# First experts: the third down block as plain fp32 from the weight buffer, and 16 weight halves dealt anew to three split buffers

## The chip, the cores and the metric

One core of one Trainium2 chip runs the whole program: one launch, batch 1, 256 tokens, fp32 in and out. The metric is the device time of that core in microseconds (us), as a median over runs.

## The reference, cut to what matters

The reference is two model blocks one after the other. The change is in the mixture of experts of the first block alone: 8 experts, the two best for each token, and in each expert a gated product of three weights.

```python
def swiglu(x, w1, w3, w2):
    return (jax.nn.silu(x @ w1) * (x @ w3)) @ w2

def moe_swiglu(x, w_router, b_router, w1, w3, w2):
    ...
    for e in range(N_EXPERTS):
        y = y + dense_gate[:, e:e + 1].astype(x.dtype) * swiglu(xt, w1[e], w3[e], w2[e])
    return y.reshape(bsz, seq, d)
```

The model width is 1024, and the width of an expert is 1408, which is 11 blocks of 128. `w1` and `w3` are 1024 x 1408, and `w2` is 1408 x 1024, all in fp32.

## The kernel before, in words

**Tiling.** The experts run one after the other in a hardware loop of 8 turns (`Fori(0, EXPERTS)`). Each expert works on up to 128 gathered tokens. Its width of 1408 is cut into three blocks of 4, 4 and 3 times 128 columns (`FF_BLOCKS`). For block b the kernel multiplies by a gate piece `g<b>` and an up piece `u<b>`, forms the hidden values `h<b>` on VectorE, transposes them on TensorE (`t<b>`) and multiplies by the down piece `d<b>`. All three down pieces add into the same two PSUM banks, 4 and 5. So an expert has nine weight units, in the order of `M1_STREAM`: g0, u0, g1, u1, d0, g2, u2, d1, d2.

**Weights.** SyncE (SP) loads a unit from HBM with one DMA, 2 MB for blocks 0 and 1 and 1.5 MB for block 2, into a ring of three slots (`RING = 3`, `slot(u)`; `sb_ring` in the trace). d2 of one expert and g1 of the next use the same slot. SP walks its list in order: before the load of unit j it waits (in the loop of the `sync` block) until the unit three places ahead has been read.

**Split.** The products aim at full fp32 precision with faster matmuls on rounded operands (fp32r). A weight unit is cut into two halves a and b. For half i, ScalarE copies the half to a rounded tile `wh` (`split_high`, line 1564), and VectorE subtracts that from the half and stores the rest in `wl` (`split_low`, line 1569). There are three such pairs of buffers (`SPLITS = 3`), and half i uses pair i modulo 3. TensorE then makes three matmuls for each product (`three`): high by high, low by high, high by low. An expert has 18 halves: numbers 0 and 1 are g0, 2 and 3 are u0, 4 and 5 are g1, 6 and 7 are u1, 8 and 9 are d0, 10 and 11 are g2, 12 and 13 are u2, 14 and 15 are d1, 16 and 17 are d2. The activations are split in the same way: `hth` and `htl` are the high and low parts of the transposed hidden values (ScalarE line 1670, VectorE line 1768), `xeh` and `xel` those of the gathered tokens (lines 1653 and 1740).

**Waits.** `split_high` waits on TensorE's count for the half that last used the same pair of buffers, so half 15 waits for half 12 (u2a), and halves 0, 1 and 2 of the next expert wait for halves 15, 16 and 17 (d1b, d2a, d2b).

**Order.** Each engine's order is written out by hand in `moe1_tensor`, `moe1_scalar` and `moe1_vector`. Every step has a name in `M1_PE`, `M1_ACT` or `M1_DVE`, and `at(...)` turns a name into a semaphore count. The places that matter here are these.

- TensorE: g0, then the four matmuls that add the expert before into the output (`combine_tensor`, plain fp32, 128x512), u0, g1, t0, u1, d0, g2, t1, u2, then `seltrans_tensor` and `dispatch_tensor` (they gather the tokens of the next expert), t2 (waits for h2 of VectorE), d1, d2.
- ScalarE, at the end of a turn: halves 9 to 14, `silu(2)`, `turned(1)`, halves 15 and 16, the copies after the dispatch, `turned(2)`, half 17. At the start of the next: halves 0, 1, 2, `outputs()` (waits for d2), halves 3 and 4, `silu(0)`, halves 5 to 8.
- VectorE, at the end of a turn: the low halves 11 to 14, `turned(1)`, low half 15, `hidden(2)` (which makes h2, line 1763), low half 16, the low parts of the gathered tokens, `turned(2)`, low half 17.
- SP: the loop of `expert_load`, with one wait ahead of each load.

```python
            act.wait_ge(sem("m1_pe"), at(M1_PE, it, M1_HALVES[i - SPLITS], 1 if i < SPLITS else 0))
            act.activation(wh[i % SPLITS][:, 0:half_size(i)], half_raw(i), ACT.Copy).then_inc(sem("m1_high"), 1)
```

Of the kernel before, what the change touches and what calls it, by code (L numbers as in the profile page):

```python
# [16 lines left out]
F32 = mybir.dt.float32  # L17
# [8 lines left out]
SEQ, D = 256, 1024  # L26
# [50 lines left out]
def program(nc, I, out, upto="all"):  # L77
    ctx = ExitStack()
    with ctx:
# [1429 lines left out]
        def seltrans_tensor(pe, step, b):  # L1509
            for h in range(HALVES):  # L1510
# [14 lines left out]
        sw = Carver(split, 0, SPLIT)  # L1525
        xeh, xel = sw(DC, P), sw(DC, P)
        hth, htl = sw(2, 4, P), sw(2, 4, P)
        wh = [sw(HALF) for _ in range(SPLITS)]
        wl = [sw(HALF) for _ in range(SPLITS)]

        M1_PE = Order(3, ["g0a", "g0b", "c0", "c1", "c2", "c3", "u0a", "u0b", "g1a", "g1b", "t0", "u1a", "u1b", "d0a", "d0b",
                          "g2a", "g2b", "t1", "u2a", "u2b", "st", "x0", "x1", "t2", "d1a", "d1b", "d2a", "d2b"])
        M1_ACT = Order(2, ["y0", "y1", "s0", "s1", "th0", "s2", "th1", "st", "xh0", "xh1", "th2"])
        M1_DVE = Order(6, ["c0", "c1", "c2", "c3", "h0", "tl0", "sg0", "sg1", "s0", "s1", "h1", "tl1", "h2", "xl0", "xl1", "tl2"])
        M1_STREAM = ["g0", "u0", "g1", "u1", "d0", "g2", "u2", "d1", "d2"]
        M1_HALVES = [s + ab for s in M1_STREAM for ab in "ab"]
        NH = len(M1_HALVES)
        PE1, ACT1, DVE1 = len(M1_PE.names), len(M1_ACT.names), len(M1_DVE.names)  # L1540

# [17 lines left out]
        def split_high(act, it, i):  # L1559

            if i % 2 == 0:
                unit_ready_it(act, U_MOE1 + i // 2, it, UNITS_EXPERT)
            act.wait_ge(sem("m1_pe"), at(M1_PE, it, M1_HALVES[i - SPLITS], 1 if i < SPLITS else 0))
            act.activation(wh[i % SPLITS][:, 0:half_size(i)], half_raw(i), ACT.Copy).then_inc(sem("m1_high"), 1)  # L1564

        def split_low(v, it, i):

            v.wait_ge(sem("m1_high"), it * NH + (i + 1))
            v.tensor_tensor(wl[i % SPLITS][:, 0:half_size(i)], half_raw(i), wh[i % SPLITS][:, 0:half_size(i)].bitcast(F32),  # L1569
                            ALU.subtract).then_inc(sem("m1_split"), 1)  # L1570

        def moe1_tensor(pe):
# [8 lines left out]
            pe.drain().then_inc(step, 1)  # L1581
            pe.wait_ge(dved, 4)
            dispatch_tensor(pe, step, xres, 2, 3)
            with pe.Fori(0, EXPERTS) as it:
                def three(o, ah, al, i, cols, first, last):

                    h, l = wh[i % SPLITS][:, cols], wl[i % SPLITS][:, cols]
# [35 lines left out]

                pe.wait_ge(dved, at(M1_DVE, it, "tl2", 1))
# [15 lines left out]
                pe.wait_ge(dved, at(M1_DVE, it, "tl1"))  # L1640
                turn(2, bank[7])
                down(1)
                down(2)
            pe.wait_ge(actd, M1_ACT.first + EXPERTS * ACT1 + 2)
            combine_tensor(pe, step)

        def moe1_scalar(act):
# [8 lines left out]
                for i in range(2):  # L1656
                    act.activation(e_out[:, 512 * i:512 * i + 512], bank[4 + i][:, :], ACT.Copy).then_inc(step, 1)
            for i in range(2):
                act.wait_ge(ped, 1 + i + 1)
                gathered(i)  # L1660
            with act.Fori(0, EXPERTS) as it:
                def silu(b):
                    n = FF_BLOCKS[b] * P
                    act.wait_ge(ped, at(M1_PE, it, f"g{b}b"))
                    act.wait_ge(dved, at(M1_DVE, it, f"h{(b - 2) % 3}", 1 if b < 2 else 0))
                    act.activation(e_silu[b % 2][:, 0:n], bank[2 * (b % 2)][:, 0:n], ACT.Silu).then_inc(step, 1)

# [50 lines left out]
        def moe1_vector(v):  # L1718
# [28 lines left out]
            with v.Fori(0, EXPERTS) as it:  # L1747
# [589 lines left out]
        def _(sp):  # L2337
# [5 lines left out]
            def dense(u, first):  # L2343

                load(u, I["w_dense"][DENSE_AT[first] + u - first])

            def released(u):

                if u < 0:
# [365 lines left out]
```

## Time and profile before

| what | value |
|---|---|
| median of 3 runs | 1888.09 us (1887.85 to 1892.72) |
| span of the profiled execution, first to last instruction | 1885.6 us |
| mean granted TensorE clock over the span | 0.914 |
| TensorE busy in the span | 1613.8 us (86%) |
| VectorE, ScalarE busy | 1103.5 us (59%), 700.6 us (37%) |
| loop of the first experts in the span | about 741 to 1177 us |
| moved by DMA | 442.82 MB, mean 235 GB/s |

The trace comes from one execution. Its own time is shown as the span alone, which is 2.5 us under the median of the runs; that difference is what lies around the span. Names such as L1564 are lines of the kernel. All helpers for matmuls record line 215, so matmuls are told apart by their tiles: `sb_split` holds the split weights and activations, `sb_ring` the weight slots, `sb_work` the rest. A plain fp32 matmul shows as two records, a rounded one as one record.

### The profile page before, as it was taken

To read this page: it belongs to the slowest core of one execution; us is meant where nothing else is said; L and a number is where in the kernel's file an instruction comes from. 1 tells how busy PE (TensorE), PEld (TensorE's weight loads), DVE (VectorE), ACT (ScalarE), POOL (GpSimd) and SP (SyncE) were. 2 spreads that over 40 slices of the span, in tenths; PEclk is the share of its full clock that TensorE was granted. 3 is DMA by queue.
4 is the path that set the end of the run, shared out by engine and by line. 5 is a ranking of instruction groups with operands and counts; after the bars stand their busy time and mean duration, and the time that the engine had idled before them with its cause. 6 is when DMAs were issued, how large, how long until landed. Compare 5 with 4: busy or idle time off the path is not lost.

```text
span 1885.6 us, 25406 instructions
## 1 busy us (share of the span) xinstructions
PE 1613.8 (86%) x9980; PEld 1187.4 (63%) x9980; DVE 1103.5 (59%) x1621; ACT 700.6 (37%) x920; POOL 133.3 (7%) x79
## 2 busy tenths in 40 slices
PE   5896976999774486999999999497699999999995
PEld 5896845898673365888888888386444343443434
DVE  6946646999848755888888887765321212112136
ACT  4443104444320133777677776241112121211222
POOL 5540000000015400000000000000000000000000
PEclk9888987999875596999999999798799999999998
DMA  8321013544530042888888888173299999999950
GB/s 324 135 90 46 3 45 119 192 177 160 231 112 1 0 179 84 306 326 318 305 312 328 332 316 326 40 318 129 110 408 425 422 423 426 421 424 423 423 213 23
DMA packets 36217, 442.82 MB, mean 235 GB/s; under 512 B 5296, under 2 KB 5680, under 8 KB 8624
## 3 DMA queue, kind: packets, MB, share of 16 engines
q1 hardware_dynamic: 33264, 433.58, 58.3%
q10 hardware_dynamic: 2880, 8.23, 1.2%
q8 instruction: 51, 0.84, 0.2%
q14 instruction: 22, 0.18, 0.0%
HBM read 440.74 MB, written 1.05 MB: 234 GB/s over the span
## 4 chain that ended last, share of the span: by engine, by line
PE 54%; DVE 6%; ACT 1%; issue 0%; DVEq 0%; ACTq 0%
PE psum L215 53%; DVE sb_split L1569 1%; ACT sb_split L1564 1%; DVE sb_work L1972 1%; DVE sb_small L290 1%; PE psum L1608 1%; PE psum L1511 0%; PE psum L1858 0%; DVE sb_ring_r L260 0%; DVE sb_xres L1808 0%; DVE sb_work L349 0%; DVEq L211 0%; PE psum L331 0%; DVE sb_work L313 0%; DVE sb_xres L310 0%
## 5 line engine op out<-in xcount | busy, mean ns | idle before, releaser
L215 PE MATMUL psum<-sb_work 64*64 64x64 f32 (+11 forms) x3472 | 444.2, 374 | 96.1 <-POOL sb_work L1428 40.3
L215 PEld LDWEIGHTS psum<-sb_work 128*64 128x64 f32 (+5 forms) x3472 | 254.3, 169 | 266.2 <-issue 187.2
L215 PE MATMUL psum<-sb_split 128*128 128x512 f32 (+1 forms) x1680 | 376.8, 383 | 8.0 <-DVE sb_split L1569 8.0
L215 PEld LDWEIGHTS psum<-sb_split 128*128 128x128 f32 x1680 | 309.7, 189 | 65.6 <-DVE sb_split L1569 11.2
L1569 DVE TENSOR_TENSOR sb_split<-sb_ring,sb_split 128x2048 fp32r<-128x2048 f32 (+1 forms) x144 | 302.5, 2111 | 75.2 <-ACT sb_split L1564 74.3
L1564 ACT ACTIVATE sb_split<-sb_ring 128x2048 fp32r<-128x2048 f32 (+1 forms) x144 | 253.8, 1774 | 116.5 <-PE psum L215 106.7
L215 PE MATMUL psum<-sb_ring,sb_work 128*64 128x512 f32 (+1 forms) x848 | 207.9, 597 | 2.9 <-ACT sb_work L1881 1.3
L215 PEld LDWEIGHTS psum<-sb_ring,sb_work 128*64 128x64 f32 (+1 forms) x848 | 69.2, 143 | 135.9 <-issue 134.8
L215 PE MATMUL psum<-sb_xT_r,sb_ring_r 128*128 128x256 f32 x512 | 146.9, 287 | 0.0
L1970 DVE TENSOR_TENSOR sb_work<-sb_work,psum 128x512 f32<-128x512 f32 x16 | 11.0, 687 | 188.2 <-ACT sb_work L1891 188.2
L1891 ACT ACT_TABLE_LOAD x16 | 20.5, 1283 | 264.2 <-PE psum L215 264.2
L1802 DVE TENSOR_TENSOR sb_work<-sb_work,psum 128x512 f32<-128x512 f32 x104 | 69.9, 685 | 72.1 <-PE psum L215 72.1
L215 PEld LDWEIGHTS psum<-sb_xT_r,sb_ring_r 128*128 128x128 f32 x512 | 100.4, 196 | 0.2
L215 PE MATMUL psum<-sb_gx_r,sb_gw_r 128*128 128x256 f32 x384 | 76.5, 300 | 26.3 <-POOL sb_ring_r L434 14.3
L1952 DVE TENSOR_TENSOR sb_work<-sb_consts,sb_work 128x128 f32<-128x128 f32 x66 | 16.1, 286 | 115.7 <-PE psum L215 115.6
L215 PEld LDWEIGHTS psum<-sb_gx_r,sb_gw_r 128*128 128x128 f32 x384 | 65.6, 209 | 26.8 <-issue 26.8
L215 PE MATMUL psum<-sb_xT_r,sb_lnp_r 128*128 128x256 f32 x224 | 65.5, 292 | 10.8 <-DVE sb_ring_r L1068 10.4
L1068 DVE TENSOR_TENSOR sb_ring_r<-sb_ring,sb_lnp_r 128x1024 fp32r<-128x1024 f32 x44 | 53.6, 1222 | 21.2 <-ACT sb_lnp_r L1018 20.5
L215 PE MATMUL psum<-sb_ffn_r,sb_lnp_r 128*128 128x256 f32 x224 | 64.4, 287 | 0.0
L727 DVE SCALAR_TENSOR_TENSOR sb_work<-sb_work,sb_small 128x256 f32<-128x256 f32 x72 | 62.5, 869 | 2.6
L434 POOL TENSOR_TENSOR sb_ring_r<-sb_ring,sb_gw_r 128x1024 fp32r<-128x1024 f32 x24 | 60.7, 2529 | 46.2 <-ACT sb_gw_r L430 46.2
L1018 ACT ACTIVATE sb_lnp_r<-sb_ring 128x1024 fp32r<-128x1024 f32 x44 | 46.2, 1054 | 40.2 <-PE psum L215 16.4
(386 smaller groups left out, 2337.3 us busy)
## 6 DMA issues: line engine op xcount, KB each, us to landing
sb_ring<-moe_wide SPq DMA_DIRECT2D x48, 2048.0 KB, 8.2
sb_ring<-moe_up SPq DMA_DIRECT2D x48, 2048.0 KB, 11.5
sb_work<-moe_down SPq DMA_DIRECT2D x32, 2048.0 KB, 10.5
sb_ring<-w_dense SPq DMA_DIRECT2D x25, 2048.0 KB, 8.0
sb_ring<-moe_last SPq DMA_DIRECT2D x24, 1536.0 KB, 6.7
sb_work<-moe_up SPq DMA_DIRECT2D x16, 2048.0 KB, 13.1
sb_ring<-ffn_wide SPq DMA_DIRECT2D x12, 2048.0 KB, 8.3
sb_ring<-ffn_last SPq DMA_DIRECT2D x6, 1536.0 KB, 6.7
```

What stands on the lines that cost most here:

```text
L215: return nc.tensor.matmul(o, lhsT, rhs, start=start, stop=stop, **kw)
L290: ins = v.bn_stats(stats[:, h, j, :], y[:, h, 512 * j:512 * j + 512])
L434: eng.tensor_tensor(gd_piece(ring_r, s), gd_piece(ring, s), gd_buffer(s).bitcast(F32), ALU.subtract)\
L727: ins = v.scalar_tensor_tensor(acc, raw[:, c, k:k + SEQ], conv_w[:, c, k:k + 1], acc, ALU.mult, ALU.add)
L1018: act.activation(ff_buffer(s), ff_piece(ring, s), ACT.Copy).then_inc(sem("ffn_high"), 1)
L1068: v.tensor_tensor(ff_piece(ring_r, s), ff_piece(ring, s), ff_buffer(s).bitcast(F32), ALU.subtract)\
L1564: act.activation(wh[i % SPLITS][:, 0:half_size(i)], half_raw(i), ACT.Copy).then_inc(sem("m1_high"), 1)
L1569: v.tensor_tensor(wl[i % SPLITS][:, 0:half_size(i)], half_raw(i), wh[i % SPLITS][:, 0:half_size(i)].bitcast(F32), ALU.subtract).then_inc(s ...
L1608: ins = pe.transpose(o[:, c * P:(c + 1) * P], e_hid[:, c * P:(c + 1) * P], ident)
L1802: return v.tensor_tensor(y, y, combine_bank(i), ALU.add)
L1891: act.activation(e_silu[0], bank[0][:, :], ACT.Silu).then_inc(step, 1)
L1972: v.tensor_copy(e_hidT[:, :, :], bank3(2)).then_inc(step, 1)
```

## The change

The third down block d2 is no longer split. The hidden values of block 2 are copied once from PSUM as plain fp32 (`hid_plain`, a view of the tile `e_hidT`), and TensorE multiplies them by the weight unit as it lies in the ring slot (`down_plain`), 3 blocks by 2 halves of 512 columns, as six plain fp32 matmuls in place of eighteen rounded ones.

- ScalarE drops the high halves 16 and 17, VectorE drops the low halves 16 and 17 and the low part of the hidden values of block 2.
- The 16 halves left are dealt to the three pairs of buffers by `SPLIT_HOME = [0, 1, 2] * 5 + [1]`. Halves 0 to 14 stay where they were; half 15 goes to pair 1 in place of pair 0, so it waits for half 13 (u2b). Of the next expert half 0 waits for half 12 (u2a), half 1 for half 15 (d1b), half 2 for half 14 (d1a).
- The slot of d2 is released by TensorE's step `d2` and no longer by VectorE's last split; SP waits for that ahead of the load of g1 of the next expert.
- The first counts of `m1_pe` are shifted so that waits that look back a turn stay positive.

```diff
+        hid_plain = e_hidT[:, 0:FF_BLOCKS[2], :]
...
-        M1_DVE = Order(6, ["c0", "c1", "c2", "c3", "h0", "tl0", "sg0", "sg1", "s0", "s1", "h1", "tl1", "h2", "xl0", "xl1", "tl2"])
-        M1_STREAM = ["g0", "u0", "g1", "u1", "d0", "g2", "u2", "d1", "d2"]
+        M1_DVE = Order(6, ["c0", "c1", "c2", "c3", "h0", "tl0", "sg0", "sg1", "s0", "s1", "h1", "tl1", "h2", "xl0", "xl1"])
+        M1_STREAM = ["g0", "u0", "g1", "u1", "d0", "g2", "u2", "d1"]
...
+        SPLIT_HOME = [0, 1, 2] * 5 + [1]
+        SPLIT_BEFORE = [max(j for j in range(-len(SPLIT_HOME), i) if SPLIT_HOME[j] == SPLIT_HOME[i]) for i in range(len(SPLIT_HOME))]
...
-            act.wait_ge(sem("m1_pe"), at(M1_PE, it, M1_HALVES[i - SPLITS], 1 if i < SPLITS else 0))
-            act.activation(wh[i % SPLITS][:, 0:half_size(i)], half_raw(i), ACT.Copy).then_inc(sem("m1_high"), 1)
+            act.wait_ge(sem("m1_pe"), at(M1_PE, it, M1_HALVES[SPLIT_BEFORE[i]], 1 if SPLIT_BEFORE[i] < 0 else 0))
+            act.activation(wh[SPLIT_HOME[i]][:, 0:half_size(i)], half_raw(i), ACT.Copy).then_inc(sem("m1_high"), 1)
...
+                def down_plain():
+                    unit_ready_it(pe, U_MOE1 + 8, it, UNITS_EXPERT)
+                    pe.wait_ge(actd, at(M1_ACT, it, "th2"))
+                    w = slot(U_MOE1 + 8).rearrange("p (c n) -> p c n", c=UNIT // D)
+                    for c in range(FF_BLOCKS[2]):
+                        for n in range(2):
+                            ins = mm(bank[4 + n][:, :], hid_plain[:, c, :], w[:, c, 512 * n:512 * n + 512],
+                                     False, c == FF_BLOCKS[2] - 1)
+                    ins.then_inc(step, 1)
...
-                down(2)
+                down_plain()
...
-                    act.activation(hth[:, b % 2, 0:FF_BLOCKS[b], :], bank3(6 if b == 0 else 7)[:, 0:FF_BLOCKS[b], :], ACT.Copy)\
+                    o = hid_plain if b == 2 else hth[:, b % 2, 0:FF_BLOCKS[b], :]
+                    act.activation(o, bank3(6 if b == 0 else 7)[:, 0:FF_BLOCKS[b], :], ACT.Copy)\
...
-                high(15, 16)
+                high(15)
...
-                high(17)
...
-                low(16)
...
-                turned(2)
-                low(17)
...
+            def expert_unit_read(e, i):
+
+                if i == UNITS_EXPERT - 1:
+                    sp.wait_ge(sem("m1_pe"), at(M1_PE, e, "d2"))
+                else:
+                    sp.wait_ge(sem("m1_split"), e * NH + 2 * (i + 1))
...
-                        sp.wait_ge(sem("m1_split"), it * NH + 2 * (j - RING + 1))
+                        if j < RING:
+                            expert_unit_read(it - 1, UNITS_EXPERT + j - RING)
+                        else:
+                            expert_unit_read(it, j - RING)
```

How the instructions move, at three places. First TensorE at the end of a turn, from the second half of d1 (`psum<-sb_split`) over d2 to the end of the loop, before:

```order
L215 MATMUL psum<-sb_split 128x512 [waits m1_split]
L215 MATMUL psum<-sb_split 128x512 x11
L1612 REGISTER_ALU
L1593 REGISTER_ALU [waits m1_dve]
L215 MATMUL psum<-sb_split 128x512 [waits m1_split]
L215 MATMUL psum<-sb_split 128x512 x11
L1593 REGISTER_ALU
L215 MATMUL psum<-sb_split 128x512 [waits m1_split]
L215 MATMUL psum<-sb_split 128x512 x5
L1584 REGISTER_ALU
```

and after:

```order
L215 MATMUL psum<-sb_split 128x512 [waits m1_split]
L215 MATMUL psum<-sb_split 128x512 x11
L202 ISA
L1631 REGISTER_ALU [waits unit_loaded0]
L215 MATMUL psum<-sb_ring,sb_work 128x512 [waits m1_act]
L215 MATMUL psum<-sb_ring,sb_work 128x512 x5
L1589 REGISTER_ALU
```

The 12 and 6 matmuls on split operands have become 6 that read the ring slot and `sb_work`, behind a wait for the load and for ScalarE.

Second, ScalarE from the copy of half 14 (the first row) to the end of the turn, where the copies of 128x2048 from `sb_ring` are the halves, before:

```order
L1564 ACTIVATE sb_split<-sb_ring 128x2048 [waits m1_pe]
L1665 REGISTER_ALU [waits m1_pe]
L1666 ACTIVATE sb_work<-psum 128x384 [waits m1_dve]
L1669 REGISTER_ALU
L1670 ACTIVATE sb_split<-psum 128x512 [waits m1_pe]
L1563 REGISTER_ALU
L1564 ACTIVATE sb_split<-sb_ring 128x2048 [waits m1_pe]
L202 REGISTER_ALU
L1563 REGISTER_ALU [waits unit_loaded0]
L1564 ACTIVATE sb_split<-sb_ring 128x2048 [waits m1_pe]
L1688 REGISTER_ALU
L1689 ACTIVATE sb_work<-psum 128x256 [waits m1_pe]
```

and after:

```order
L1568 ACTIVATE sb_split<-sb_ring 128x2048 [waits m1_pe]
L1680 REGISTER_ALU [waits m1_pe]
L1681 ACTIVATE sb_work<-psum 128x384 [waits m1_dve]
L1684 REGISTER_ALU
L1686 ACTIVATE sb_split<-psum 128x512 [waits m1_pe]
L1567 REGISTER_ALU
L1568 ACTIVATE sb_split<-sb_ring 128x2048 [waits m1_pe]
L1704 REGISTER_ALU
L1705 ACTIVATE sb_work<-psum 128x256 [waits m1_pe]
```

Half 16 is gone behind half 15. Half 15 stands where it stood, behind `silu(2)` and `turned(1)`; the count of `m1_pe` that it waits for is the one that the table gives (u2b in place of u2a).

Third, VectorE from the low half 15 (the first row) on, before:

```order
L1569 TENSOR_TENSOR sb_split<-sb_ring,sb_split 128x2048 [waits m1_high]
L1759 REGISTER_ALU
L1760 REGISTER_ALU [waits m1_act]
L1762 REGISTER_ALU [waits m1_pe]
L1763 TENSOR_TENSOR sb_work<-sb_work,psum 128x384 [waits m1_pe]
L1568 REGISTER_ALU
L1569 TENSOR_TENSOR sb_split<-sb_ring,sb_split 128x2048 [waits m1_high]
L1791 REGISTER_ALU
L1740 TENSOR_TENSOR sb_split<-psum,sb_split 128x512 [waits m1_act]
```

and after:

```order
L1574 TENSOR_TENSOR sb_split<-sb_ring,sb_split 128x2048 [waits m1_high]
L1774 REGISTER_ALU
L1775 REGISTER_ALU [waits m1_act]
L1777 REGISTER_ALU [waits m1_pe]
L1778 TENSOR_TENSOR sb_work<-sb_work,psum 128x384 [waits m1_pe]
L1805 REGISTER_ALU
L1755 TENSOR_TENSOR sb_split<-psum,sb_split 128x512 [waits m1_act]
```

The low half 16 is gone; `hidden(2)` (128x384) still stands behind the low half 15.

## Rows read from the trace of the kernel before

**Rows 1.** Page; loop: length, PE, PEld, DVE, ACT, POOL busy, clock, DMA share, GB/s.

```profile
span 1885.6 us, 25406 instructions
...
741.00:1176.70 435.70, 433.93 (x2104) 362.34 (x2104) 358.82 (x271) 308.44 (x245) 0.00 (x0) 0.99 0.84 315
```

**Rows 2.** Who waited for whom, in the expert loop: total us, times, longest.

```profile
PEld psum L215 <- DVE sb_split L1569: 11.2, 8, 6.4
```

**Rows 3.** Timeline, TensorE weight loads and matmuls around the combine of one expert.

```profile
911.26 0.41 PEld L215 LDWEIGHTS psum<-sb_work 128*128 128x128 f32 x2
...
914.92 10.63 PEld L215 LDWEIGHTS psum<-sb_split 128*128 128x128 f32 x47 [0.24 <-issue]
```

**Rows 4.** Timeline, ScalarE's copies of halves 5, 8, 12 and 13, same expert.

```profile
917.85 1.92 ACT L1564 ACTIVATE sb_split<-sb_ring 128x2048 fp32r<-128x2048 f32 x1 [2.34 <-PE psum L215]
...
926.01 1.92 ACT L1564 ACTIVATE sb_split<-sb_ring 128x2048 fp32r<-128x2048 f32 x1 [0.80 <-PE psum L215]
...
937.38 1.49 ACT L1564 ACTIVATE sb_split<-sb_ring 128x1536 fp32r<-128x1536 f32 x1 [1.23 <-PE psum L215]
...
939.49 1.49 ACT L1564 ACTIVATE sb_split<-sb_ring 128x1536 fp32r<-128x1536 f32 x1 [0.61 <-PE psum L215]
```

**Rows 5.** Timeline, the end of the same expert: u1 to g2; u2; half 15; h2; t2; d1 and d2.

```profile
926.17 15.37 PE L215 MATMUL psum<-sb_split 128*128 128x512 f32 x72
...
941.73 4.42 PE L215 MATMUL psum<-sb_split 128*128 128x384 f32 x24
...
944.90 3.71 ACT L1564 ACTIVATE sb_split<-sb_ring 128x2048 fp32r<-128x2048 f32 x2
...
947.00 2.28 DVE L1569 TENSOR_TENSOR sb_split<-sb_ring,sb_split 128x2048 fp32r<-128x2048 f32 x1
...
949.20 0.55 DVE L1763 TENSOR_TENSOR sb_work<-sb_work,psum 128x384 f32<-128x384 f32 x1
...
949.79 0.31 PEld L1608 LDWEIGHTS psum<-sb_consts,sb_work 128*128 128x128 f32 x3
...
950.10 9.80 PE L215 MATMUL psum<-sb_split 128*128 128x512 f32 x42
```

**Rows 6.** Timeline, into the next expert: VectorE's part of half 0, then g0.

```profile
957.81 2.29 DVE L1569 TENSOR_TENSOR sb_split<-sb_ring,sb_split 128x2048 fp32r<-128x2048 f32 x1 [2.35 <-ACT sb_split L1564]
...
960.15 2.12 PE L215 MATMUL psum<-sb_split 128*128 128x512 f32 x8 [0.25 <-DVE sb_split L1569]
```

**Rows 7.** Timeline of SP, loads of g1 and u1; DMA view, landing time of g1, then of d0.

```profile
901.41 0.33 SPq L2341 DMA_DIRECT2D sb_ring<-moe_wide  x1
...
908.85 0.33 SPq L2341 DMA_DIRECT2D sb_ring<-moe_wide  x1
...
sb_ring<-moe_wide SPq DMA_DIRECT2D x1, 2048.0 KB, 8.2
...
sb_ring<-moe_wide SPq DMA_DIRECT2D x1, 2048.0 KB, 10.0
```

**Rows 8.** DMA view at the program's start: the first and the second load of 2 MB.

```profile
sb_ring<-w_dense SPq DMA_DIRECT2D x1, 2048.0 KB, 9.5
...
sb_ring<-w_dense SPq DMA_DIRECT2D x1, 2048.0 KB, 13.9
```

**Rows 9.** Timeline, the same expert's start: g0, then ScalarE's table load and silu 0.

```profile
905.91 5.73 PE L215 MATMUL psum<-sb_split 128*128 128x512 f32 x24 [0.25 <-DVE sb_split L1569]
...
913.61 1.28 ACT L1666 ACT_TABLE_LOAD   x1
...
914.90 0.60 ACT L1666 ACTIVATE sb_work<-psum 128x512 f32<-128x512 f32 x1
```

**Rows 10.** Timeline, matmuls of the second experts, two 64-column tiles side by side.

```profile
1384.13 7.09 PE L215 MATMUL psum<-sb_ring,sb_work 128*64 128x512 f32 x32
```

**Rows 11.** Timeline, TensorE behind idle time: first g0 of the loop, last combine behind it.

```profile
740.87 8.26 PE L215 MATMUL psum<-sb_split 128*128 128x512 f32 x24 [6.23 <-DVE sb_split L1569]
...
1178.14 3.70 PE L215 MATMUL psum<-sb_work 128*128 128x512 f32 x8 [1.18 <-ACT sb_work L1657]
```

More of the change, by code:

```diff
@@ L1527, in program @@
         hth, htl = sw(2, 4, P), sw(2, 4, P)
+        hid_plain = e_hidT[:, 0:FF_BLOCKS[2], :]
         wh = [sw(HALF) for _ in range(SPLITS)]
         wl = [sw(HALF) for _ in range(SPLITS)]
-        M1_PE = Order(3, ["g0a", "g0b", "c0", "c1", "c2", "c3", "u0a", "u0b", "g1a", "g1b", "t0", "u1a", "u1b", "d0a", "d0b",
-                          "g2a", "g2b", "t1", "u2a", "u2b", "st", "x0", "x1", "t2", "d1a", "d1b", "d2a", "d2b"])
+        M1_PE = Order(11, ["g0a", "g0b", "c0", "c1", "c2", "c3", "u0a", "u0b", "g1a", "g1b", "t0", "u1a", "u1b", "d0a", "d0b",
+                          "g2a", "g2b", "t1", "u2a", "u2b", "st", "x0", "x1", "t2", "d1a", "d1b", "d2"])
         M1_ACT = Order(2, ["y0", "y1", "s0", "s1", "th0", "s2", "th1", "st", "xh0", "xh1", "th2"])
-        M1_DVE = Order(6, ["c0", "c1", "c2", "c3", "h0", "tl0", "sg0", "sg1", "s0", "s1", "h1", "tl1", "h2", "xl0", "xl1", "tl2"])
-        M1_STREAM = ["g0", "u0", "g1", "u1", "d0", "g2", "u2", "d1", "d2"]
+        M1_DVE = Order(6, ["c0", "c1", "c2", "c3", "h0", "tl0", "sg0", "sg1", "s0", "s1", "h1", "tl1", "h2", "xl0", "xl1"])
+        M1_STREAM = ["g0", "u0", "g1", "u1", "d0", "g2", "u2", "d1"]
         M1_HALVES = [s + ab for s in M1_STREAM for ab in "ab"]
+        SPLIT_HOME = [0, 1, 2] * 5 + [1]
+        SPLIT_BEFORE = [max(j for j in range(-len(SPLIT_HOME), i) if SPLIT_HOME[j] == SPLIT_HOME[i]) for i in range(len(SPLIT_HOME))]
         NH = len(M1_HALVES)
@@ L1562, in split_high @@
                 unit_ready_it(act, U_MOE1 + i // 2, it, UNITS_EXPERT)
-            act.wait_ge(sem("m1_pe"), at(M1_PE, it, M1_HALVES[i - SPLITS], 1 if i < SPLITS else 0))
-            act.activation(wh[i % SPLITS][:, 0:half_size(i)], half_raw(i), ACT.Copy).then_inc(sem("m1_high"), 1)
+            act.wait_ge(sem("m1_pe"), at(M1_PE, it, M1_HALVES[SPLIT_BEFORE[i]], 1 if SPLIT_BEFORE[i] < 0 else 0))
+            act.activation(wh[SPLIT_HOME[i]][:, 0:half_size(i)], half_raw(i), ACT.Copy).then_inc(sem("m1_high"), 1)
         def split_low(v, it, i):
             v.wait_ge(sem("m1_high"), it * NH + (i + 1))
-            v.tensor_tensor(wl[i % SPLITS][:, 0:half_size(i)], half_raw(i), wh[i % SPLITS][:, 0:half_size(i)].bitcast(F32),
+            home = SPLIT_HOME[i]
+            v.tensor_tensor(wl[home][:, 0:half_size(i)], half_raw(i), wh[home][:, 0:half_size(i)].bitcast(F32),
                             ALU.subtract).then_inc(sem("m1_split"), 1)
@@ L1580, in moe1_tensor @@
             step, actd, dved = sem("m1_pe"), sem("m1_act"), sem("m1_dve")
-            pe.drain().then_inc(step, 1)
+            pe.drain().then_inc(step, M1_PE.first - 2)
             pe.wait_ge(dved, 4)
@@ L1585, in three @@
                 def three(o, ah, al, i, cols, first, last):
-                    h, l = wh[i % SPLITS][:, cols], wl[i % SPLITS][:, cols]
+                    h, l = wh[SPLIT_HOME[i]][:, cols], wl[SPLIT_HOME[i]][:, cols]
                     mm(o, ah, h, first, False)
@@ L1620, in down @@
                                             slice(D * c + 512 * n, D * c + 512 * n + 512),
-                                            b == 0 and cc == 0, b == 2 and cc == FF_BLOCKS[2] - 1)
+                                            b == 0 and cc == 0, False)
                         ins.then_inc(step, 1)
-                pe.wait_ge(dved, at(M1_DVE, it, "tl2", 1))
+                def down_plain():
[7 more added lines that the diff above has]
+                    ins.then_inc(step, 1)
+                pe.wait_ge(dved, at(M1_DVE, it, "xl1", 1))
                 up("g0", bank[0])
@@ L1658, in moe1_scalar @@
             for i in range(2):
-                act.wait_ge(ped, 1 + i + 1)
+                act.wait_ge(ped, M1_PE.first - 2 + i + 1)
                 gathered(i)
@@ L1676, in moe1_scalar @@
                 high(0, 1, 2)
-                act.wait_ge(ped, at(M1_PE, it, "d2b", 1))
+                act.wait_ge(ped, at(M1_PE, it, "d2", 1))
                 outputs()
@@ L2363, in released @@
                 elif u < U_WIN2:
-                    sp.wait_ge(sem("m1_split"), 2 * (u - U_MOE1 + 1))
+                    e, i = divmod(u - U_MOE1, UNITS_EXPERT)
+                    expert_unit_read(e, i)
                 elif u < U_WOUT2:
@@ L2407, in expert_load @@
                 def expert_load(e, j):
-                    s = M1_STREAM[j]
+                    s = (M1_STREAM + ["d2"])[j]
                     if s in WIDE:
```

## The prediction

> **What bounds the kernel now.** I read the page first, for the span, and then the stretches view for the loop of the first experts, since the change touches nothing else [rows 1]. The loop takes 435.7 us, TensorE is busy for 433.9 of them at a granted clock of 0.99, VectorE for 359 and ScalarE for 308. So the loop is bound by TensorE: work that leaves the other two engines is worth something only where TensorE waits for it, and a wait that is added on TensorE's path is paid in full. The view of waits shows how little TensorE waits now: its weight loads wait 11.2 us for the low halves, 6.4 of it once, at the loop's start [rows 2]. The other seven waits hold 4.8 us, one at each turn of the loop. Last I read the timeline of one expert, for paces and for the order of events where the wait of half 15 changes [rows 3 to 6].
>
> **Paces.** ScalarE's copies of halves 5 and 8 each start when TensorE has finished a half, three halves apart: 926.01 - 917.85 = 8.16 us, 2.72 a half of 12 rounded matmuls of 512 columns, 0.2267 each [rows 4]. Halves 12 and 13, one half of 384 columns apart, give 2.11 us [rows 4]. For plain fp32 of 128x512 there is the combine, with the same tile shapes as the new product. Its eight records and one rounded matmul lie between 911.26 and 914.92 [rows 3]: 3.66 - 0.23 = 3.43 us, 0.429 a record, two records a matmul.
>
> **1. d2 itself.** Eighteen rounded matmuls go: 18 x 0.2267 = 4.08 us. Six plain ones come, 12 records: 12 x 0.429 = 5.15 us. TensorE does 1.07 us more in each expert, and nothing covers it, as it is the bound: 8 x 1.07 = +8.6 us. The bounds: the combine reads `sb_work` and not the ring; if the ring slot cost no more than the 7.09 / 32 = 0.22 us a record of the second experts, where two tiles of 64 columns lie side by side [rows 10], d2 would take 2.66 us; above, I allow 5% on 5.15. I take the combine, whose matmuls have the same shape.
> The Trainium skill, "TensorE: Matmul & The Clock Gate", section "Back-to-back issue gap", gives an isolated matmul N/2.4 + 2.5 ns at full clock, 215.8 ns for 512 columns. By that the 18 would be 3.88 us, this term (an estimate from that page) 10.1 in place of 8.6, and the sum 1.5 us higher. The rows say 226.7 ns, and I go by them.
>
> **2. What ScalarE and VectorE drop.** ScalarE drops two copies and VectorE three subtractions in each expert. They worked beside TensorE, so this is worth nothing in itself.
>
> **3. The wait at g0.** Half 0 of the next expert waited for d1b. Now it waits for u2a, long done. Without a wait g0 would have started 42 x 0.2267 = 9.52 us behind d1, at 959.62, and it started at 960.15 [rows 5, 6]: 0.53 us. The bounds are the 0.25 us on the matmul row [rows 6] and 4.8 / 7 = 0.69 on the weight loads [rows 2]. With the change half 0 is split while d1 runs. Half 1 waits for d1b, and its copy and subtraction (1.92 and 2.29 us, as for other halves [rows 4, 6]) fit into the 5.15 us of d2. The wait goes: 7 x 0.53 = -3.7 us.
>
> **4. Half 15 waits longer, and h2 stands behind it.** This is the term on which my forecast rests. Before, half 15 waited for u2a, which was over, and ScalarE copied it from 944.90. VectorE subtracted from 947.00 to 949.28, then `hidden(2)` ran from 949.20 to 949.75, and TensorE's t2 started at 949.79 [rows 5], right behind it and right behind the dispatch: no slack. Now half 15 waits for u2b. u2 starts at 941.73 [rows 5] and has two halves of 2.11, so it ends at 945.95. From the end of a TensorE half to ScalarE's start take 0.33 us: g2a ended at 926.17 + 48 x 0.2267 + 2.11 = 939.16, and half 13 started at 939.49 [rows 4, 5]. So the copy of half 15 runs from 946.28 to 948.20, VectorE from 948.23 to 950.51, `hidden(2)` until 950.98, and t2 starts at 951.02 in place of 949.79. TensorE stands for 1.23 us with nothing to do, as d1, d2 and the next g0 stand behind t2 in its order. Queued behind half 15 on ScalarE are the copies after the dispatch and `turned(2)`; they are not needed before d2. In all 8 experts: 8 x 1.23 = +9.8 us. The bounds: 0, if ScalarE finds u2b done; 1.5 us, if h2 and the transposes react 0.3 slower. The rows give 1.2, since ScalarE is free at 944.90 and u2b is 1 us away.
>
> **5. Loads.** SP's wait ahead of the load of g1 is now for d2 on TensorE. Let E be the end of d2. Before, g1 was asked for at 901.41, 4.5 us ahead of g0 at 905.91 [rows 7, 9]; now at about E + 0.5 (0.33 as for ScalarE, and the hand to SP). It lands 8.2 us later [rows 7], at E + 8.7. ScalarE copies half 4 until 10.6, loads its table and does `silu(0)` (1.28 and 0.60 [rows 9]) until 12.5, copies half 5 until 14.4; VectorE is done at 16.7. TensorE wants half 5 at E + 5.44 (g0) + 3.43 (combine) + 5.44 (u0) + 2.72 (g1a) = E + 17.03. It fits by 0.3 us. u1 was asked for at 908.85 [rows 7]; it is queued behind g1 on SP and now follows at once. I price this at nothing, with 0 and 1.5 us an expert as bounds (first rival). Behind the loop the later release costs nothing: a norm stands ahead of the first use of the load that follows.
>
> **Sum.** 8.6 + 9.8 - 3.7 = +14.7 us. On the profiled execution that is a span of 1885.6 + 14.7 = 1900.3; the median of the runs lies 2.5 above its span, so I forecast 1888.1 + 14.7 = **1902.8 us**. A turn of the loop would take 1.77 us longer. About 0.3%, 5.7 us, is what a measurement of this kernel can tell from no change.
>
> **Rivals.**
> *g1 comes late.* Price: a load that had another ahead of it landed after 10.0 us in place of 8.2 [rows 7]. If u1 directly behind g1 takes as much from it, half 5 is ready at E + 18.5, 1.5 us late, in 7 turns: +10.5 us, 1913.3 us. It decides from a landing time of 8.5 us on. For it: the two now go out together. Against it: at the program's start loads queued together landed one after the other, at 9.5 and 13.9 us [rows 8], so the first didn't share with those behind it. Chance 0.10.
> *The wait of half 15 is hidden.* Terms 1 and 3 alone: 8.6 - 3.7 = +4.9, 1893.0 us, no measurable change. It needs u2b to be over when ScalarE gets there. The rows leave 946.28 - 944.90 = 1.4 us between ScalarE's being free and that moment. Chance 0.09.
> *d2 gets cheaper: not slower.* Place: the 12 records of `down_plain`; price: 0.22 us a record in place of 0.429 [rows 10], so 2.66 us for d2 and 8 x (2.66 - 4.08) = -11.4 us. It decides from 0.34 us a record down, where d2 costs what it did. With terms 3 and 4 this is -11.4 - 3.7 + 9.8 = -5.3, 1882.8 us, and 1873.0 without term 4. Against it: in those rows each matmul fills half the columns, here it fills all 128. Chance 0.03, of which 0.02 is faster by over 0.3%.
> *The clock falls.* If TensorE came back at its low level after each new stand at t2: the first g0 of the loop, behind 6.23 us of idleness, took 8.26 us in place of 5.73 [rows 9, 11], 2.5 us more, 8 times: +20 us on top, 1923 us. Against it: behind 1.18 us of idleness the last combine took 3.70 us for eight records, full pace [rows 11], and the new stand is as long as that. The Trainium skill, same page, section "A second HAM failure mode: psum-queue depth-cycling", says that frequent short stops between groups of matmuls bring the clock down; by that rule this would be the case. The trace is against it for a stop each turn of this length: the loop has one now and keeps 0.99. Chance 0.04.
>
> **How the numbers follow.** My forecast has 0.74 and spans 1897 to 1907 by the bounds of terms 3 and 4 and a part of the loads. The range 1895 to 1912 takes in all of it and half of the late g1. Slower by over 0.3% (above 1893.8): 0.74 + 0.10 + 0.04 = 0.88. Within 0.3%: 0.09 + 0.01 = 0.10. Faster: 0.02.
>
> **What would show it.** In the profile after: the six matmuls on `sb_ring` and `sb_work` in the loop at 0.43 us a record; t2's weight loads waiting about 1.2 us for `hidden(2)` in each expert; half 15 idle on ScalarE until u2b ends; no wait of g0 for a low half; g1 landing in under 8.5 us, with no wait of g1b; a turn of 56.0 us in place of 960.15 - 905.91 = 54.24 [rows 6, 9]. I am wrong if t2 doesn't wait, if a record on the ring takes much less than 0.43 us, or if the matmuls of g1 or t0 wait for VectorE.

## The result and the profile after

The changed kernel is slower: 1906.42 us (median of 4 runs, 1904.77 to 1909.3) against 1889.80 us before (4 runs). The ratio is 1.0086, 95% interval 1.0073 to 1.0099. I had forecast 1902.8 us, 14.7 over the kernel before; it is 16.6. The profiled execution is 17.4 us longer (before: 1885.6).

```profile
span 1903.0 us, 25229 instructions
```

To see how much of that is the loop, I measure in each trace from the start of the first combine in the loop to the start of the combine behind the loop. These are the first, sixth and seventh combines and the last one, in the timeline of TensorE after.

```profile
750.20 3.59 PE L215 MATMUL psum<-sb_work 128*128 128x512 f32 x8
...
1030.02 3.59 PE L215 MATMUL psum<-sb_work 128*128 128x512 f32 x8
...
1085.98 3.59 PE L215 MATMUL psum<-sb_work 128*128 128x512 f32 x8
...
1193.76 3.70 PE L215 MATMUL psum<-sb_work 128*128 128x512 f32 x8 [1.18 <-ACT sb_work L1672]
```

A turn takes 1085.98 - 1030.02 = 55.96 us; I had said 56.0. From first to last it is 443.56 us, against 429.17 before (748.97 to 1178.14, [rows 11] for the end; the first combine before is the line below): **+14.4 us in the loop**. The other 3.0 us of this trace lie outside: 1.2 ahead of the first combine and 1.8 behind the start of the last.

```profile
748.97 3.59 PE L215 MATMUL psum<-sb_work 128*128 128x512 f32 x8
```

The view of waits of the loop, after (total us, times, longest), has a line that was not there before.

```profile
PEld psum L1613 <- DVE sb_work L1778: 9.5, 8, 1.2
...
PEld psum L215 <- DVE sb_split L1574: 8.1, 8, 6.4
```

TensorE waits for h2 (L1778) in all eight experts, 1.2 us each. The wait for low halves, 11.2 us in [rows 2], is 8.1, of which 6.4 is the loop's start as before; the rest are the 0.24 us that the weight-load row always shows behind a plain matmul, and the matmul row shows none.

The timeline from u2 of one expert to g0 of the next, after. These rows answer to [rows 5, 6].

```profile
948.30 4.44 PE L215 MATMUL psum<-sb_split 128*128 128x384 f32 x24
...
952.78 1.91 ACT L1568 ACTIVATE sb_split<-sb_ring 128x2048 fp32r<-128x2048 f32 x1 [1.12 <-PE psum L215]
...
954.72 2.29 DVE L1574 TENSOR_TENSOR sb_split<-sb_ring,sb_split 128x2048 fp32r<-128x2048 f32 x1 [1.00 <-ACT sb_split L1568]
...
956.93 0.55 DVE L1778 TENSOR_TENSOR sb_work<-sb_work,psum 128x384 f32<-128x384 f32 x1
...
957.53 0.31 PEld L1613 LDWEIGHTS psum<-sb_consts,sb_work 128*128 128x128 f32 x3 [1.19 <-DVE sb_work L1778]
```

Half 15 now starts 952.78 - 948.30 = 4.48 us behind the start of u2 (before: 944.90 - 941.73 = 3.17), and ScalarE stands for 1.12 us ahead of it. The copy, the low half and `hidden(2)` follow without a gap, and t2 is 1.19 us late. Then comes d2 (here one expert earlier).

```profile
901.87 5.74 PE L215 MATMUL psum<-sb_split 128*128 128x512 f32 x24
...
903.96 1.92 ACT L1568 ACTIVATE sb_split<-sb_ring 128x2048 fp32r<-128x2048 f32 x1
...
907.45 5.31 PE L215 MATMUL psum<-sb_ring,sb_work 128*128 128x512 f32 x12
907.65 3.72 ACT L1568 ACTIVATE sb_split<-sb_ring 128x2048 fp32r<-128x2048 f32 x2 [1.77 <-PE psum L215]
...
909.59 4.49 DVE L1574 TENSOR_TENSOR sb_split<-sb_ring,sb_split 128x2048 fp32r<-128x2048 f32 x2 [1.39 <-ACT sb_split L1568]
...
912.20 6.05 PE L215 MATMUL psum<-sb_split 128*128 128x512 f32 x24
```

The twelve records of the plain d2 take from 907.45 to about 912.6: 0.43 us each. Half 0 is copied under d1, from 903.96. Half 1 waits for d1b and is ready at 911.9, in time. g0 starts without a wait: its row has no idle time ahead of it.

### The profile page after: what moved, and what is told of

The parts are those of the page before. It is cut to its first block, busy times and chain, and to the rows that moved or that the text cites. A ratio compares the mean times of both kernels' runs of the same rounds, so it can differ in the third digit from the quotient of the medians.

```text
span 1903.0 us, 25229 instructions
## 1 busy us (share of the span) xinstructions
PE 1621.2 (85%) x9932; PEld 1179.2 (62%) x9932; DVE 1073.8 (56%) x1597; ACT 679.8 (36%) x904; POOL 133.3 (7%) x79
## 4 chain that ended last, share of the span: by engine, by line
PE 54%; DVE 5%; issue 1%; ACT 1%; DVEq 0%; ACTq 0%; PEldq 0%
PE psum L215 53%; ACT sb_split L1568 1%; PE psum L1613 1%; DVE sb_work L1984 1%; DVE sb_small L290 1%; PE psum L1870 0%; DVE sb_ring_r L260 0%; PE psum L1511 0%; DVE sb_xres L1820 0%; DVE sb_work L349 0%; DVE sb_work L1778 0%; DVEq L211 0%; PE psum L331 0%; DVE sb_work L313 0%; DVE sb_split L1574 0%
## 5 line engine op out<-in xcount | busy, mean ns | idle before, releaser
L215 PE MATMUL psum<-sb_split 128*128 128x512 f32 (+1 forms) x1536 | 346.4, 384 | 6.2 <-DVE sb_split L1574 6.2
L1574 DVE TENSOR_TENSOR sb_split<-sb_ring,sb_split 128x2048 fp32r<-128x2048 f32 (+1 forms) x128 | 274.4, 2157 | 114.0 <-ACT sb_split L1568 113.8
L215 PEld LDWEIGHTS psum<-sb_split 128*128 128x128 f32 x1536 | 283.7, 189 | 58.4 <-DVE sb_split L1574 8.1
L1568 ACT ACTIVATE sb_split<-sb_ring 128x2048 fp32r<-128x2048 f32 (+1 forms) x128 | 230.9, 1810 | 125.6 <-PE psum L215 88.3
L215 PE MATMUL psum<-sb_ring,sb_work 128*64 128x512 f32 (+1 forms) x944 | 250.2, 596 | 2.6 <-ACT sb_work L1893 1.3
L215 PEld LDWEIGHTS psum<-sb_ring,sb_work 128*64 128x64 f32 (+1 forms) x944 | 87.4, 147 | 155.3 <-issue 153.6
```

The lines of the kernel that those rows point to most:

```text
L215: return nc.tensor.matmul(o, lhsT, rhs, start=start, stop=stop, **kw)
L1568: act.activation(wh[SPLIT_HOME[i]][:, 0:half_size(i)], half_raw(i), ACT.Copy).then_inc(sem("m1_high"), 1)
L1574: v.tensor_tensor(wl[home][:, 0:half_size(i)], half_raw(i), wh[home][:, 0:half_size(i)].bitcast(F32), ALU.subtract).then_inc(sem("m1_split ...
```

## The experiments

The theory: three terms, d2 itself (+), the wait of t2 for h2 (+), the wait of g0 gone (-), and nothing else. The loop, from combine to combine as above, is the finer measure, because it leaves out what varies outside. It comes from one profiled execution of each kernel, and the ratio from all its runs, each set beside runs of the kernel before that were made with it. Against the kernel before:

| run | loop, us | against before | ratio of the times, 95% interval |
|---|---|---|---|
| before | 429.17 | | |
| changed kernel | 443.56 | +14.4 | 1.0086 (1.0073 to 1.0099) |
| e1_home0 | 440.86 | +11.7 | 1.0045 (1.0028 to 1.0063) |
| e1_again (one run) | 435.62 | +6.5 | |
| e2_h2_first | 433.73 | +4.6 | 1.0023 (1.0014 to 1.0032) |
| e3_before_wait | 438.61 | +9.4 | 1.0044 (1.0031 to 1.0057) |
| e4_d2_twice | 484.83 | +55.7 | 1.0299 (1.0284 to 1.0314) |
| e5_g1_later | 461.09 | +31.9 | 1.0176 (1.0160 to 1.0192) |
| e6_quarters | 429.77 | +0.6 | 0.9984 (0.9975 to 0.9993) |
| e7_home0_h2_first | 433.92 | +4.8 | 1.0021 (1.0012 to 1.0030) |
| e8_quarters_h2_first | 428.72 | -0.5 | 0.9978 (0.9968 to 0.9987) |
| e9_quarters_both | 424.81 | -4.4 | 0.9972 (0.9960 to 0.9983) |

**e1_home0: half 15 back to waiting for u2a.**

```diff
-        SPLIT_HOME = [0, 1, 2] * 5 + [1]
+        SPLIT_HOME = [0, 1, 2] * 5 + [0]
```

> The changed kernel, but half 15 goes to pair 0, so it waits for u2a again. Theory (three terms: d2 itself +1.07 us, the wait of t2 for hidden(2) +1.2, the wait at g0 gone -0.5, in each expert): t2 no longer waits, and half 0 of the next expert, which now waits for d1b, is ready 4.6 us behind it and is covered by the 5.15 us of d2, so g0 doesn't wait either. A turn of 54.8 us in place of 55.96, about +5 us against the kernel before (ratio 1.0025, up to 1.004 if what lies outside the loop stays as in the first comparison). Rival A (the wait of half 15 is not what delays t2, the plain block costs all of it): no gain, ratio 1.0086. Rival B (one wait takes the place of the other): t2 is on time, but g0 waits again by 0.5 us or more, ratio 1.005 or above.

It met none of the three. The loop is 11.7 us longer than before, where the theory gives 4.9, and g0 did not wait again. One of the seven full turns took 54.73 us, as the theory says, the others 55.07 to 56.63. This was one of the slower executions of e1 (1902.95 us; its median is 1899.95, between 1895.36 and 1905.96). The timeline of a long turn, and the landing time of its load of d1:

```profile
950.95 1.92 ACT L1568 ACTIVATE sb_split<-sb_ring 128x2048 fp32r<-128x2048 f32 x1 [3.07 <-DMA sb_ring<-moe_wide]
...
953.62 1.91 ACT L1568 ACTIVATE sb_split<-sb_ring 128x2048 fp32r<-128x2048 f32 x1
...
955.71 2.28 DVE L1574 TENSOR_TENSOR sb_split<-sb_ring,sb_split 128x2048 fp32r<-128x2048 f32 x1
...
957.91 0.55 DVE L1778 TENSOR_TENSOR sb_work<-sb_work,psum 128x384 f32<-128x384 f32 x1
...
958.51 0.31 PEld L1613 LDWEIGHTS psum<-sb_consts,sb_work 128*128 128x128 f32 x3 [1.86 <-DVE sb_work L1778]
...
sb_ring<-moe_wide SPq DMA_DIRECT2D x1, 2048.0 KB, 9.8
```

Half 14 (the first half of d1) waits 3.07 us for its load, which landed after 9.8 us and not about 8.0. Half 15 stands behind half 14, and `hidden(2)` behind half 15. So it is the same chain, pulled at another end: TensorE waits 1.86 us for h2, which has nothing to do with d1. Over the eight experts of this trace t2 is late by what half 14's wait has over 1.2 us. In the changed kernel's trace half 14 waits 1.2 to 1.7 us for its DMA, and half 15 then waits 0.8 to 1.2 us more for u2b, so there it doesn't show. The kernel before has no room either: its half 14 waits 0.9 to 1.3 us.

**e2_h2_first: in the changed kernel, `hidden(2)` ahead of low half 15.**

```diff
                 turned(1)
+                hidden(2)
                 low(15)
-                hidden(2)
```

> The changed kernel, with hidden(2) ahead of low half 15 in VectorE's order; half 15 still waits for u2b. Theory: what TensorE waits for at t2 is hidden(2) alone, so t2 starts right behind the dispatch, and half 15 is split as late as now, 3 us before d1b needs it. A turn of 54.8 us, ratio to the kernel before 1.0025 to 1.004. Rival A (t2 waits for something else that the late half 15 delays, such as ScalarE's copies): t2 still starts about 1 us late, ratio 1.0086. Rival B (low half 15 becomes late for d1b): a new wait of TensorE in d1, ratio in between.

As the theory says. The second, third and last combine of this trace, with the d2 between the first two of these:

```profile
803.63 3.59 PE L215 MATMUL psum<-sb_work 128*128 128x512 f32 x8
...
847.72 5.31 PE L215 MATMUL psum<-sb_ring,sb_work 128*128 128x512 f32 x12
858.36 3.59 PE L215 MATMUL psum<-sb_work 128*128 128x512 f32 x8
...
1182.61 3.70 PE L215 MATMUL psum<-sb_work 128*128 128x512 f32 x8 [1.18 <-ACT sb_work L1672]
```

A turn is 858.36 - 803.63 = 54.73 us, and t2 no longer waits. The difference to the changed kernel is 443.56 - 433.73 = 9.8 us, 1.23 an expert: the whole of the second term goes with two lines in another order, while half 15 still waits for u2b. Two loads of d1 landed late in this trace as well (9.8 and 9.9 us), and their turns took 54.73 and 54.74.

**e3_before_wait: the kernel before, with the longer wait alone.**

```diff
-            act.wait_ge(sem("m1_pe"), at(M1_PE, it, M1_HALVES[i - SPLITS], 1 if i < SPLITS else 0))
+            act.wait_ge(sem("m1_pe"), at(M1_PE, it, M1_HALVES[13 if i == 15 else i - SPLITS], 1 if i < SPLITS else 0))
```

> The kernel before, with all 18 halves, and one edit: half 15 waits for u2b (and so for u2a too). Theory: the longer wait alone puts hidden(2) 1.2 us later and t2 with it; a turn of 55.4 us in place of 54.24, +9.8 us, ratio 1.005. The wait of g0 stays as before. Rival A (the wait costs only together with the plain block, or is hidden): ratio 1.000. Rival B (half 16 behind half 15 on ScalarE, and the copies behind it, come late as well): more than 1.2 us a turn, ratio above 1.006.

The loop is 9.4 us longer (forecast 9.8). Its waits:

```profile
PEld psum L1608 <- DVE sb_work L1763: 9.5, 8, 1.2
```

The same line as in the changed kernel, with all 18 halves in place. So the term is that of the wait, and needs nothing of the plain block. The copies behind half 15 added nothing to it (rival B).

**e4_d2_twice: the six plain matmuls issued twice.**

```diff
-                    for c in range(FF_BLOCKS[2]):
-                        for n in range(2):
...
+                    for r in range(2):
+                        for c in range(FF_BLOCKS[2]):
+                            for n in range(2):
```

> The changed kernel with the six plain matmuls of d2 issued twice, which leaves a wrong sum: the third down block is added twice. Theory: all of it lies on TensorE's path at 0.429 us a record, 12 records more in each expert, 5.15 us, 8 x 5.15 = +41 us against the changed kernel, +58 against the kernel before, ratio 1.030; the turn takes 61.1 us. Rival (the plain block is partly covered by a wait that is there anyway, so that the first six were cheaper than they look): ratio still 1.030 here, but then the changed kernel's own excess isn't 1.07 a turn; or the records on the ring slow down when more of them run (a ring slot read by TensorE and written beside it by a DMA): above 1.031.

The loop is 484.83 - 443.56 = 41.3 us longer than the changed kernel's. Of that 0.6 is one turn in which a load of d1 that took 9.7 us held t2; the six other full turns are 5.06 to 5.11 us longer each. The row in its timeline has twice the records and the same pace, 10.46 - 5.31 = 5.15 us more.

```profile
796.43 10.46 PE L215 MATMUL psum<-sb_ring,sb_work 128*128 128x512 f32 x24
```

So the block is paid in full, and a record that reads the ring slot takes the 0.43 us of one that reads `sb_work`.

**e7_home0_h2_first: both edits, of e1 and e2.**

> The changed kernel with both edits: half 15 waits for u2a (pair 0), and hidden(2) stands ahead of low half 15. Theory: in the first experiment t2 still waited in those experts where the load of d1 landed late (9.6 us in place of 8.0), because half 14, half 15 and hidden(2) form one chain behind that load; with hidden(2) ahead of low half 15 this is cut, so a late d1 costs nothing: a turn of 54.75 us throughout, +4.6 us in the loop, ratio 1.0025. Rival (the late start comes from pair 0 itself, through half 0, which now waits for d1b): turns of 55 to 56.6 us as in the first experiment, ratio 1.0045.

All full turns take 54.73 to 54.87 us, though three loads of d1 landed late here too (9.8 to 10.3 us). This is half 14 of the seventh expert:

```profile
1113.00 1.92 ACT L1568 ACTIVATE sb_split<-sb_ring 128x2048 fp32r<-128x2048 f32 x1 [3.07 <-DMA sb_ring<-moe_wide]
...
1118.61 0.36 PEld L1613 LDWEIGHTS psum<-sb_consts,sb_work 128*128 128x128 f32 x3
```

The same 3.07 us that cost e1 a wait of 1.86 at t2 cost nothing here: t2's weight loads have no idle time ahead of them. That confirms the chain, and rules out that pair 0 itself was the cause.

**e1_again: e1 once more, one run.**

> The first experiment again (half 15 in pair 0, low half 15 ahead of hidden(2)), one look. Theory: where half 14 waits for its DMA by 1.3 us as in the kernel before, the turn is 54.75; where it waits 2.8 us or more, t2 waits and the turn is longer by what is over 1.4. If the late loads of d1 are a matter of chance, they fall on other experts than in the first trace; if they belong to this order of loads, on as many (five of eight).

A late d1 held t2 in two experts of eight (0.90 and 0.34 us on the matmul rows) where it was five in the first trace; the loop took 435.62 us in place of 440.86. The room ahead of t2 was again 1.2 us, not the 1.4 I had written: a wait of 1.36 us at half 14 made a turn 0.2 longer, one of 2.31 made it 1.1 longer. So the late loads vary from run to run. But they go with the change. Of the 56 loads of d1 in the seven traces of kernels with a plain d2, 12 landed after 9.0 us or more; of the 40 in the five traces with a split d2 (before, e3, e6, e8, e9) none did, they took 7.6 to 8.3. The changed kernel's own trace has none of the late ones, so its other executions may be dearer than this one by what such loads cost (0.6 and 1.25 us at t2 in two turns of e5, which has the same wait for u2b). Why a load of the same size at the same place takes 8.0 us in one turn and 9.8 in another, no run here shows.

**e5_g1_later: the loads of g1 and u1 put off until the first half of g0 is done.**

```diff
-                        if j < RING:
+                        if j == RING - 1:
+                            sp.wait_ge(sem("m1_pe"), at(M1_PE, it, "g0a"))
+                        elif j < RING:
                             expert_unit_read(it - 1, UNITS_EXPERT + j - RING)
```

> The changed kernel, but SP waits for the first half of g0 (2.72 us more) ahead of the load of g1, and u1 behind it. Theory: in the changed kernel the low half 5 is ready only about 0.1 us ahead of g1b, so 2.6 us of the 2.72 become a wait of TensorE in each of 7 turns: +18 us on the changed kernel, ratio to the kernel before 1.018, turns of 58.6 us, and TensorE's waits in g1 and t0. Rival (the chain behind g1's load has room, as the changed kernel showed no wait there): less than 1 us a turn, ratio under 1.012.

The ratio is what was expected, 1.0176. In its timeline g1a and g1b wait for VectorE:

```profile
928.82 1.92 ACT L1568 ACTIVATE sb_split<-sb_ring 128x2048 fp32r<-128x2048 f32 x1 [6.40 <-DMA sb_ring<-moe_wide]
...
933.12 3.02 PE L215 MATMUL psum<-sb_split 128*128 128x512 f32 x12 [1.05 <-DVE sb_split L1574]
...
936.83 3.02 PE L215 MATMUL psum<-sb_split 128*128 128x512 f32 x12 [0.70 <-DVE sb_split L1574]
```

Four of the six full turns with a delayed load take 58.1 to 58.3 us, 2.1 to 2.3 over 55.96. The load is asked for 2.4 us ahead of the combine and not 5.15, a delay of 2.8. Two turns took 58.9 and 59.4, where d1 was late as well (mean of six 58.5). So the chain behind the load of g1 has 0.4 to 0.7 us of room, not the 0.1 I had written. The agreement of the ratio is in part owed to the late loads.

**e6 and e8: half 0 in two pieces, in the kernel before.** e8 has the order of e2 as well.

```diff
+            if i == 0:
+                act.activation(wh[0][:, 0:D], half_raw(0)[:, 0:D], ACT.Copy).then_inc(sem("m1_quarter"), 1)
+                act.activation(wh[0][:, D:2 * D], half_raw(0)[:, D:2 * D], ACT.Copy).then_inc(sem("m1_high"), 1)
+                return
...
+            if i == 0:
+                v.wait_ge(sem("m1_quarter"), it + 1)
+                v.tensor_tensor(wl[0][:, 0:D], half_raw(0)[:, 0:D], wh[0][:, 0:D].bitcast(F32), ALU.subtract)
+                v.wait_ge(sem("m1_high"), it * NH + 1)
...
```

> The kernel before (d2 split as it was), with one edit: half 0 is copied and subtracted in two pieces of 1024, so that VectorE starts on the first while ScalarE copies the second. Theory: half 0 is then ready 3.9 us behind d1b in place of 4.6, d2 takes 4.08, so the wait at g0 goes without the plain block: a turn of 53.7 us, -3.7 us, ratio 0.998. Rival A (the wait at g0 is not half 0 but the loop's own turn, or half 1 takes its place): ratio 1.000, turn 54.2. Rival B (t2, which has no slack, takes it up): the turn stays at 54.2 and t2 waits.

> As the run before, and hidden(2) ahead of low half 15. Theory: the same 53.7 us a turn, and no more, as t2 is on time anyway with half 15 waiting for u2a; the edit only gives it slack. Ratio 0.998. If runs of the kernel before are spread by late loads of d1, this one should be spread less. Rival: t2 was a hair late in every turn (no slack in the trace), then 0.1 to 0.2 us a turn more, ratio 0.997.

Both failed in the loop: the full turns took 54.17 to 54.42 us in e6 and 54.16 to 54.20 in e8. Rival A held, in that half 1 takes the place of half 0. e8's turns are 0.12 us shorter on average than e6's, which is the size its rival gives for a t2 that was a hair late, and its runs lie closer together (1887.53 to 1891.19; e6 1886.64 to 1892.34). In e6's timeline g0 starts on time, and its second half waits:

```profile
959.17 3.72 ACT L1568 ACTIVATE sb_split<-sb_ring 128x2048 fp32r<-128x2048 f32 x2 [0.71 <-PE psum L215]
...
961.12 6.87 DVE L1580 TENSOR_TENSOR sb_split<-sb_ring,sb_split 128x2048 fp32r<-128x2048 f32 x3 [1.22 <-ACT sb_split L1568]
...
963.47 3.01 PE L215 MATMUL psum<-sb_split 128*128 128x512 f32 x12 [0.26 <-DVE sb_split L1580]
```

Half 1 waits for d2a (959.17) and is subtracted at 961.12 + 2.29 = 963.41. g0b starts right then. Behind the wait of g0 there stood another, of half 1, that takes back what the first gave.

**e9_quarters_both: halves 0 and 1 in pieces, and the order of e2.** The edit is that of e6 with `if i < 2`.

> The kernel before (d2 split), with hidden(2) ahead of low half 15, and halves 0 and 1 each copied and subtracted in two pieces of 1024. Theory: with half 0 alone in pieces, TensorE's wait moved from g0 to its second half, since half 1 waits for d2a and is ready about 0.5 us late; with half 1 in pieces it is ready 0.3 us early, so both waits go. A turn of 53.7 us in place of 54.25, -3.7 us in the loop, ratio 0.998 (0.997 to 0.999), and 1.07 us a turn less than the kernel with plain d2 and no waits (54.75). Rival (each piece costs engine time, and the wait goes on to half 2 or to the combine): a turn of 54.1 or 54.2.

```profile
909.78 3.59 PE L215 MATMUL psum<-sb_work 128*128 128x512 f32 x8
...
963.39 3.59 PE L215 MATMUL psum<-sb_work 128*128 128x512 f32 x8
```

A turn takes 53.61 us and TensorE waits for no half after the first. Median 1883.51 us: it beats both kernels, by the ratio 0.9972 to the one before. It has no wait in the loop and a split d2, e7 has no wait in the loop and a plain d2: 433.92 - 424.81 = 9.1 us, 1.14 an expert, is the price of the plain block alone, but for about 0.1 us in the one turn of e7 with the latest load.

## Why the prediction was right, and where it was off

- **Bound by TensorE (first part).** Right. What ScalarE and VectorE dropped brought no time: e7, which drops it, and e9, which doesn't, both without any wait in the loop, differ by 9.1 us, and the pace of d2's matmuls alone gives 8.6.
- **Term 1, d2 itself.** Forecast +8.6, measured +9.1 (e7 against e9). The plain records took 0.43 us, as in [rows 3], and e4 gave 5.1 us for six matmuls where I had 5.15. The 0.5 us that are left, 0.06 an expert, stay open. The figure of the Trainium skill that I had weighed against the rows ("TensorE: Matmul & The Clock Gate", "Back-to-back issue gap") put the term at 10.1, further off than the rows did.
- **Term 3, the wait at g0.** Forecast -3.7, and the changed kernel's trace shows no wait there. By the other two terms it is worth 14.4 - 9.1 - 9.8 = -4.5; e9 against before gives -4.4. These are one measurement and not two, since both rest on e9's loop. It is 0.6 a turn, nearer the 0.69 that I had as the upper bound from the weight loads than the 0.53 that I took, and a part of it may be what e9 gains at t2 by its order (e8's turns are 0.12 us shorter than e6's).
- **Term 4, half 15 and h2.** Forecast +9.8, 1.23 an expert. Measured 9.8 by undoing it in VectorE's order (e2) and 9.4 by adding it alone (e3). This is two thirds of the result. What I had not seen is that the same chain hangs on the load of d1 as well (e1), and that this load is late at times only where d2 is plain. My sum has no term for it; in the changed kernel's trace it cost nothing, and what it costs in the median is not shown.
- **Term 5, the load of g1.** Priced at nothing, and g1 cost nothing. The load was asked for at 912.95 and landed 8.1 us later; u1, queued 0.7 behind, landed after 12.3 us. The two landed one after the other, as in [rows 8], so the first rival fell. These are the issue, the landings of g1 and u1, and the low halves 5 and 6 of the changed kernel:

```profile
912.95 1.04 SPq L2353 DMA_DIRECT2D sb_ring<-moe_wide  x2
...
sb_ring<-moe_wide SPq DMA_DIRECT2D x1, 2048.0 KB, 8.1
...
sb_ring<-moe_wide SPq DMA_DIRECT2D x1, 2048.0 KB, 12.3
...
926.85 4.57 DVE L1574 TENSOR_TENSOR sb_split<-sb_ring,sb_split 128x2048 fp32r<-128x2048 f32 x2 [0.23 <-ACT sb_split L1568]
```

  Half 5 is ready at 926.85 + 2.29 = 929.14. By the prediction's count TensorE wants it 17.03 us behind the end of d2, at 912.6 + 17.0 = 929.6. So the room is 0.5 us, where I had 0.3; e5 gives 0.4 to 0.7.
- **The rivals.** The wait of half 15 was not hidden; d2 was no cheaper than the combine; the clock did not fall: d1, right behind the stop at t2, took 5.74 us for its 24 matmuls (row at 901.87), as g0 did in [rows 9], and the granted clock from the first combine to the last is 1.00 in both kernels, the 2.4 GHz level. What the Trainium skill says of frequent short stops ("TensorE: Matmul & The Clock Gate", "A second HAM failure mode: psum-queue depth-cycling") did not come about here with one stop of 1.2 us in each turn of 56 us.
- **The sum.** Terms 8.6 + 9.8 - 3.7 = 14.7; measured 9.1 + 9.8 - 4.5 = 14.4 in the loop. That the two agree to 0.3 us is in part luck: term 1 was 0.5 too low and term 3 took off 0.8 too little. The difference of the medians has 2.2 us more than the traced loops, and where they lie is not shown. In the traces of all these kernels the first combine starts between 748.88 and 751.95 us, whatever the edit, and from the start of the last combine to the end of the span it takes 707.3 to 709.2 us, so 2 us outside the loop are within the scatter. Late loads of d1 in executions that were not profiled are the other candidate. The same caution holds for e6 and e8: their ratios are below 1 by 0.16 and 0.22%, the traced loop of e6 is 0.6 us longer than before, that of e8 explains 0.02%, and the rest stays open.

## What to carry to other kernels

When work is taken off an engine that does not bind, look at what stands behind each remaining wait in its order. Here one wait that moved by one step pushed a small operation of VectorE that TensorE needed at once, and cost as much as the new matmuls did (9.8 and 9.1 us). An operation that the binding engine waits for belongs ahead of bulk work that may be late, even if it costs nothing today. Before removing a wait, work out what is ready next: behind g0's wait stood another, and only with both gone did the loop lose 4 us. For fp32 products at full precision three rounded matmuls took less time (0.68 us for 128x512) than one plain one (0.86), so I would expect a plain one to pay only where the split of its operands binds; no run here shows such a case.

## What I had not expected of the hardware

- The time from issue to landing of one 2 MB load at one place of the loop is about 8 us in most turns and 9.6 us or more in some, with the same loads around it. It changed from run to run of the same kernel (e1: three loads of eight at 9.6 to 9.8; e1_again: one at 9.0, the rest at 7.7 to 8.5), and it was seen only where d2 is plain.
- A 2 MB load with another asked for 0.7 us behind it landed as fast (8.1 us) as alone (8.2 [rows 7]); the second landed 4.9 us after it.
